# Depthwise convolution of 31 taps: 28 taps on TensorE, the three oldest on ScalarE, GpSimd and VectorE

### Which function is being tuned?

```python
def odd_mixer(h, w_in, dw_w, dw_b, ln_g, ln_b, w_out):
    proj = h @ w_in                                  # 1024 -> 3 * 1024
    a, b, gate = jnp.split(proj, [CONV_WIDTH, 2 * CONV_WIDTH], axis=-1)
    glu = a * jax.nn.sigmoid(b)
    conv = lax.conv_general_dilated(                 # depthwise, causal, CONV_K = 31 taps
        glu, dw_w.astype(glu.dtype), window_strides=(1,), padding=[(CONV_K - 1, 0)],
        dimension_numbers=('NWC', 'WIO', 'NWC'), feature_group_count=CONV_WIDTH)
    cf = conv.astype(jnp.float32) + dw_b.astype(jnp.float32)
    mu = jnp.mean(cf, axis=-1, keepdims=True)
    var = jnp.mean(jnp.square(cf - mu), axis=-1, keepdims=True)
    cn = (cf - mu) * lax.rsqrt(var + EPS) * ln_g.astype(jnp.float32) + ln_b.astype(jnp.float32)
    y = jax.nn.silu(cn).astype(h.dtype) * jax.nn.silu(gate)
    return y @ w_out
```

### Which lines change?

`TAP_STEPS` goes from 8 to 7, so that a part covers the 28 newest taps. For the three oldest, delays 30, 29 and 28, ScalarE writes three scaled and shifted copies of the gated tile (`old_products`), GpSimd adds the three into `OLD` (`old_taps`), and VectorE adds `OLD` to the tile behind its twelve adds; `cv_ready` is now raised by that last add. ScalarE's products of tile k stand at unit 2k+2 (tile 0: unit 3), ahead of the `last_phase` of tile k-1. The zero margins of the product buffers are written once.

```diff
--- before.py
+++ after.py
@@ -56,7 +56,9 @@
 
 FILL = {1: 0, 2: 1, 3: 2, 5: 3, 6: 4, 7: 5, 8: 6}
 TAP_PHASES = 4
-TAP_STEPS = 8
+TAP_STEPS = 7
+OLD_TAPS = CK - TAP_PHASES * TAP_STEPS
+DELAY = CK - OLD_TAPS
 HEAD = TAP_PHASES * (TAP_STEPS - 1)
 GPW = S + HEAD
 CONV_AFTER = {2 * k + 4: k for k in range(KT)}
@@ -260,6 +262,10 @@
         LSQ = at("ln_sq", [P, 2, S], F32, A3 + 33728)
         GT3 = at("gate3", [P, KT, S], F32, A3 + 57344)
         TW = at("tap_w", [P, 4, 2, TAP_STEPS, P], F32R, AR + 16384)
+        OLD = at("old_taps", [P, 2, S], F32, AR + 16384 + 28672)
+        OLDP01 = at("old_tap_products", [P, 2, S], F32, A3 + 37824)
+        OLDP2 = at("old_tap_product2", [P, S], F32, A3 + 54208)
+        OLDP = (OLDP01[:, 0, :], OLDP01[:, 1, :], OLDP2[:, :])
         ABUF = at("a_buf", [P, 4, S], F32, A3 + 41920)
         CT = at("c_t", [P, 2, S], F32, A3 + 50112)
         REST = at("x_by_token", [P, NB, D], F32, A3)
@@ -323,6 +329,8 @@
         qd_ready = sem("qd_ready")
         so_filled, o_ready, s_ready = sem("so_filled"), sem("gdn_o_ready"), sem("state_ready")
         gate_done, head_gated = sem("gate_silu"), sem("head_gated")
+        old_made, old_summed = sem("old_taps_products"), sem("old_taps_summed")
+        old_half = sem("old_taps_first_sum")
         ff_conv, ff_silu = sem("ff_conv"), sem("ff_silu")
         sc_filled, sc_ready, p_exp, p_ready = (sem("scores_filled"), sem("scores_max"),
                                                sem("probs_exp"), sem("probs_ready"))
@@ -582,10 +590,12 @@
                     gp.wait_ge(tap_parts, 4 + r)
                     nc.gpsimd.tensor_tensor(EYE32[:, :], EYE32[:, :], IDENT[:, 32 * r:32 * r + 32], ADD) \
                         .then_inc(tap_parts, 1)
+                for i in range(OLD_TAPS):
+                    nc.gpsimd.memset(OLDP[i][:, 0:CK - 1 - i], 0.0).then_inc(tap_parts, 1)
                 gp.wait_ge(tap_rounded, 1)
                 nc.gpsimd.tensor_tensor(DCWL[:, 1:32, :], DCW[:, :, :], f32(DCWH[:, 1:32, :]), SUB) \
                     .then_inc(tap_parts, 1)
-                gp.wait_ge(tap_parts, 9)
+                gp.wait_ge(tap_parts, 12)
 
             def tap_weights(k, parts=(0, 1)):
 
@@ -599,9 +609,11 @@
                 for part in parts:
                     taps = (DCWH, DCWL)[part]
                     w = TW0[:, part, :, :] if k == 0 else TW[:, k % 4, part, :, :]
+                    first, n = 1 + OLD_TAPS, TAP_PHASES * TAP_STEPS
                     nc.gpsimd.tensor_tensor(w.rearrange("p j (q c) -> p (j q) c", c=32),
-                                            EYE32[:, :].unsqueeze(1).broadcast_to([P, 32, 32]),
-                                            f32(taps[:, :, k]).unsqueeze(2).broadcast_to([P, 32, 32]), MUL) \
+                                            EYE32[:, :].unsqueeze(1).broadcast_to([P, n, 32]),
+                                            f32(taps[:, first:first + n, k]).unsqueeze(2)
+                                            .broadcast_to([P, n, 32]), MUL) \
                         .then_inc(tapw_ready, 1)
 
             def add_square(i):
@@ -611,6 +623,16 @@
                     gp.wait_ge(acc5_ready, i - 1)
                 nc.gpsimd.tensor_tensor(ACC[:, :], SQ5[:, 0, :] if i == 1 else ACC[:, :], SQ5[:, i, :], ADD) \
                     .then_inc(acc5_ready, 1)
+
+            def old_taps(k):
+
+                gp.wait_ge(old_made, OLD_TAPS * (k + 1))
+                if k >= 2:
+                    gp.wait_ge(cv_ready, k - 1)
+                d = OLD[:, k % 2, DELAY:S]
+                nc.gpsimd.tensor_tensor(d, OLDP[0][:, DELAY:S], OLDP[1][:, DELAY:S], ADD).then_inc(old_half, 1)
+                gp.wait_ge(old_half, k + 1)
+                nc.gpsimd.tensor_tensor(d, d, OLDP[2][:, DELAY:S], ADD).then_inc(old_summed, 1)
 
             squares_added_at = {U7 + 1: (1, 2, 3), U7 + 3: (4, 5, 6, 7)}
             tap_weights_at = {U7 + 4: 1, U7 + 5: 2, U7 + 6: 3, U7 + 7: 4, U7 + 9: 5, U7 + 11: 6, U7 + 13: 7}
@@ -625,6 +647,8 @@
                     add_square(i)
                 if u in tap_weights_at:
                     tap_weights(tap_weights_at[u])
+                if 0 <= u - U7 - 4 < 2 * KT and (u - U7) % 2 == 0:
+                    old_taps((u - U7 - 4) // 2)
 
 
 
@@ -1089,10 +1113,20 @@
                 b = ABUF[:, (2 * k + 1) % 4, :]
                 nc.scalar.activation(b, b, ACT.Sigmoid).then_inc(sig_done, 1)
                 act.wait_ge(glu_ready, k + 1)
-                act.wait_ge(tap_parts, 9)
+                act.wait_ge(tap_parts, 12)
                 if k >= 2:
                     act.wait_ge(cv_filled, k - 1)
                 nc.scalar.activation(GH[:, k % 2, HEAD:], GLU[:, k % 2, :], ACT.Copy).then_inc(g_hi, 1)
+
+            def old_products(k):
+
+                act.wait_ge(tap_parts, 12)
+                if k >= 1:
+                    act.wait_ge(old_summed, k)
+                for i in range(OLD_TAPS):
+                    late = CK - 1 - i
+                    nc.scalar.activation(OLDP[i][:, late:S], GLU[:, k % 2, 0:S - late], ACT.Copy,
+                                         scale=DCW[:, i, k:k + 1]).then_inc(old_made, 1)
 
             def gate_silu(n):
 
@@ -1138,6 +1172,10 @@
                         gate_silu(n - 1)
                 if n >= 2:
                     split_hi(2 * u + 4)
+                if n == 3:
+                    old_products(0)
+                elif n >= 4 and n % 2 == 0 and n // 2 - 1 < KT:
+                    old_products(n // 2 - 1)
                 if n in CONV_AFTER:
                     last_phase(CONV_AFTER[n])
                 for k in SQUARES_AT.get(n, ()):
@@ -1750,11 +1788,12 @@
                 if k >= 2:
                     dve.wait_ge(g_hi, k - 1)
                     dve.wait_ge(g_lo, k - 1)
+                    dve.wait_ge(old_made, OLD_TAPS * (k - 1))
                 v.tensor_tensor(GLU[:, k % 2, :], ABUF[:, 2 * k % 4, :], ABUF[:, (2 * k + 1) % 4, :], MUL) \
                     .then_inc(glu_ready, 1)
                 dve.wait_ge(glu_ready, k + 1)
                 dve.wait_ge(g_hi, k + 1)
-                dve.wait_ge(tap_parts, 9)
+                dve.wait_ge(tap_parts, 12)
                 if k >= 2:
                     dve.wait_ge(cv_filled, k - 1)
                 v.tensor_tensor(GL[:, k % 2, HEAD:], GLU[:, k % 2, :], f32(GH[:, k % 2, HEAD:]), SUB) \
@@ -1772,11 +1811,12 @@
                             dve.wait_ge(dchain, steps[0] - 3)
                         y = CV[32 * r:32 * r + 32, k, late_by:S]
                         ins = v.tensor_tensor(y, PS[32 * q:32 * q + 32, 4 + r, 0:S - late_by], y, ADD)
-                        if q == 0 and r == 3:
-                            ins.then_inc(cv_ready, 1)
-                        else:
-                            ins.then_inc(dchain, 1)
-                            steps[0] += 1
+                        ins.then_inc(dchain, 1)
+                        steps[0] += 1
+                dve.wait_ge(dchain, steps[0])
+                dve.wait_ge(old_summed, k + 1)
+                y = CV[:, k, DELAY:S]
+                v.tensor_tensor(y, y, OLD[:, k % 2, DELAY:S], ADD).then_inc(cv_ready, 1)
 
             def center(k):
 
```

### What did one profiled run look like?

One profiled execution on the slowest core, in us unless ns is written; L12 is line 12 of the kernel. 1 busy time (PEld: TensorE's weight loads), 2 busy tenths in 40 slices (PEclk: granted clock), 3 DMA queues, 4 the chain that ended last, 5 costly groups with the idle time before them and its releaser, 6 DMA issues.

```text
span 1103.1 us, 16146 instructions
## 1 busy us (share of the span) xinstructions
PE 1083.9 (98%) x5882; PEld 876.1 (79%) x5882; DVE 671.5 (61%) x971; ACT 456.3 (41%) x801; POOL 499.8 (45%) x375
## 2 busy tenths in 40 slices
PE   8999989999999999999999999999999999999997
PEld 7788768788788888888888888877778778888786
DVE  6876776516766666666641222548754757986863
ACT  6335312255744333333333334345464543243663
POOL 5444632132455444444444445433347686632451
PEclk9999989999999999999999999999999999999999
DMA  9954612151223323232322325322115222212222
GB/s 245 136 86 72 81 40 40 37 134 59 77 89 102 114 76 114 76 114 76 114 73 99 105 79 151 115 77 78 39 51 141 54 80 78 77 40 78 77 77 77
DMA packets 101722, 97.29 MB, mean 88 GB/s; under 512 B 4896, under 2 KB 95776, under 8 KB 101280
## 3 DMA queue, kind: packets, MB, share of 16 engines
q1 hardware_dynamic: 101232, 95.71, 31.9%
q10 hardware_dynamic: 432, 0.79, 0.2%
HBM read 94.38 MB, written 2.10 MB: 87 GB/s over the span
## 4 chain that ended last, share of the span: by engine, by line
PE 88%; DVE 7%; ACT 2%; issue 2%; DMA 0%; POOL 0%; POOLq 0%; DVEq 0%; SPq 0%; ACTq 0%
PE ps L1930 25%; PE ps L1932 25%; PE ps L1931 25%; PE ps L2467 4%; DVE x_a L1232 1%; PE ps L2134 1%; DVE acc L1243 1%; DVE conv L1774 1%; PE ps L2402 1%; PE ps L2413 1%; DVE tt L1344 1%; ACT x_a L677 1%; PE ps L2390 1%; PE ps L2184 1%; PE ps L2169 0%
## 5 line engine op out<-in xcount | busy, mean ns | idle before, releaser
L539 POOL TENSOR_TENSOR w_lo<-raw,w_hi 128x512 fp32r<-128x512 f32 (+1 forms) x330 | 446.9, 1364 | 573.6 <-ACT w_hi L660 573.2
L660 ACT ACTIVATE w_hi<-raw 128x512 fp32r<-128x512 f32 (+1 forms) x330 | 201.4, 621 | 260.7 <-PE ps L1932 249.4
L1930 PE MATMUL ps<-x_a,w_hi 128*128 128x512 f32 x624 | 253.3, 406 | 10.2 <-DVE scratch L1300 3.5
L1932 PE MATMUL ps<-x_a,w_lo 128*128 128x512 f32 x624 | 245.0, 393 | 0.0
L1931 PE MATMUL ps<-x_a,w_hi 128*128 128x512 f32 x624 | 244.7, 392 | 0.0
L1930 PE MATMUL ps<-x_b,w_hi 128*128 128x512 f32 x416 | 162.5, 391 | 0.1
L1932 PE MATMUL ps<-x_b,w_lo 128*128 128x512 f32 x416 | 161.9, 389 | 0.0
L1931 PE MATMUL ps<-x_b,w_hi 128*128 128x512 f32 x416 | 161.9, 389 | 0.0
L1930 PEld LDWEIGHTS ps<-x_a,w_hi 128*128 128x128 f32 x624 | 118.1, 189 | 44.7 <-issue 9.1
L1931 PEld LDWEIGHTS ps<-x_a,w_hi 128*128 128x128 f32 x624 | 118.3, 190 | 25.1 <-issue 2.2
L1932 PEld LDWEIGHTS ps<-x_a,w_lo 128*128 128x128 f32 x624 | 118.0, 189 | 25.4
(11 more groups left out here) (349 smaller groups left out, 1502.5 us busy)
## 6 DMA issues: line engine op xcount, KB each, us to landing
raw<-in_w_up SPq DMA_DIRECT2D x44, 512.0 KB, 4.0
raw<-in_w_in SPq DMA_DIRECT2D x31, 512.0 KB, 8.0
raw<-in_c_w_in SPq DMA_DIRECT2D x24, 512.0 KB, 4.6
raw<-in_a_w_in SPq DMA_DIRECT2D x18, 512.0 KB, 4.5
raw<-in_w_down SPq DMA_DIRECT2D x16, 512.0 KB, 3.9
raw<-in_w_out SPq DMA_DIRECT2D x8, 512.0 KB, 4.0
raw<-in_c_w_out SPq DMA_DIRECT2D x8, 512.0 KB, 4.2
raw<-in_w_down SPq DMA_DIRECT2D x8, 384.0 KB, 3.3
```

Of the source, the lines that this page charges most:

```text
L539: nc.gpsimd.tensor_tensor(ring_half(WL, n), raw_half(n), f32(ring_half(WH, n)), SUB) \
L660: nc.scalar.activation(ring_half(WH, n), raw_half(n), ACT.Copy).then_inc(w_hi, 1)
L1930: mm(out, w_hi_, x_hi_, start=first, stop=False)
L1932: return mm(out, w_lo_, x_hi_, start=False, stop=last)
```

### How long did it take before?

| | before |
|---|---|
| median of 3 runs | 1103.23 us (1103.13 to 1104.79) |
| span of the profiled execution | 1103.1 us |
| TensorE busy | 1083.9 us (98%) |
| VectorE busy | 671.5 us (61%) |
| ScalarE busy | 456.3 us (41%) |
| GpSimd busy | 499.8 us (45%) |
| mean granted clock of TensorE | 0.994 |

### What happened to the run time?

The kernel now needs 0.61% more time.

| | before | after |
|---|---|---|
| median (runs side by side) | 1103.93 us (1101.89 to 1104.79, 6 runs) | 1108.85 us (1106.3 to 1111.2, 6 runs) |
| ratio, 95% interval | | 1.0061 [1.0044, 1.0077] |
| span of the profiled execution (its own time) | 1103.1 us | 1104.4 us (1106.3) |
| first convolution part starts | 894.60 | 889.21 |
| last convolution part ends | 1019.25 | 1020.04 |

What follows compares the result with a forecast made beforehand. The prediction took a per-tile loop through ScalarE and VectorE to bound the convolution stage: last part ending 5.6 us later, plus 0.8 us up to the layer-norm sums, +6.4 us in all, giving 1109.6 us (range 1105.5 to 1112.5).

Steps and rivals of the forecast that it cites:

- The saving: TensorE's convolution parts: each takes 5.04 us in place of 5.76, 0.72 less, or 5.8 us over eight.
- The loop: Per-tile loop through ScalarE and VectorE: 14.75 + 0.75 + 1.75 + 0.65 = 17.9 us, longer than TensorE's new 16.15.
- The turn of tile 3: VectorE's first add of tile 3 to its first add of tile 4: claimed to take 18.1 us.
- The start of tile 3: VectorE's first add of tile 3, behind the three centerings: put at 957.3, where it was 953.89 before.
- GpSimd has idle time for its two adds: GpSimd in the convolution stage: its two new adds fit its idle time and add nothing to the sum.
- The tail: Last part's end to the layer-norm sums, VectorE's path of 11.38 us: the added add lengthens it by 0.8.
- The other side: Convolution stage: ScalarE does the products in its waits, TensorE sets the pace, 1098.2 us; chance of faster 0.07.

### Why was the prediction right, and where its steps missed?

It said 1109.6 us (1105.5 to 1112.5), 6.4 us slower, with a chance of 0.87 for slower. Measured were 1108.85 us and a ratio of 1.0061; the stage from the first convolution part to the layer-norm sums grew by 6.90 us in the traces. The mechanism was the right one; that the sum came so close was in part luck, as two of its terms were off in opposite directions (below). A part is TensorE's work on the convolution of one tile of 128 channels, 0 to 7; a turn is the time from VectorE's first add of one tile to its first add of the next.

**Main cause.** The time of the stage is no longer set by TensorE but by a loop through VectorE and ScalarE that repeats for each tile of 128 channels: VectorE's twelve adds, centering and sums, eviction, ScalarE's sigmoid, VectorE's gating, ScalarE's high part and weight copy, ScalarE's copy of the next tile's last phase, adds again. The change puts three ScalarE products (1.87 us from first to last end) and one VectorE add (0.78 us mean) into it, and GpSimd's new adds shift work that stretches VectorE's operations. A turn of 17.83 us (tile 4 to 5) stands against 16.16 of TensorE, which stalls ahead of the parts for 5.6 us in four waits. Most of the loss arises a little earlier: the turns of tiles 2 and 3 grew from 19.06 and 15.86 us to 21.32 and 19.84, by 6.2 us together. Each piece was shown to count by taking it away: without VectorE's add the kernel was level with before (1.0000); without GpSimd's adds 1.0032; without ScalarE's products 1.0021; with the products only moved behind the phase copy 1.0036; with all three gone 0.9947, the whole gain of the dropped tap step. In the traces the three single removals shorten the stage by 6.1, 3.2 and 4.1 us (VectorE's add, GpSimd's adds, ScalarE's products), all three together by 12.4. So the pieces don't simply add up; that each only counts once the loop is longer than TensorE's turn fits this but was not tested by itself.

**The saving.** Predicted: a part takes 5.04 us, which saves 5.8 us over eight. Measured 5.06 us (889.21 to 894.27), and with 28 taps on TensorE and nothing added the stage was 5.50 us shorter.

**The loop.** Predicted turns of 17.9 and 17.1 us for tiles 4 and 5; measured 17.83 and 17.07. That length was read from the trace before, with the new work added: 14.75 us between VectorE's first add and the end of ScalarE's weight copy, although ScalarE was busy for just 46.98 us of 124.5 and VectorE for 97.92. Neither busy share warned of it; the 1.13 us for which ScalarE's phase copy had waited for TensorE in the kernel before did. The Trainium skill, Perfetto Trace Analysis, Identifying the Most-Contended Engine, says to optimize the engine of highest occupancy first, and for TensorE to judge the headroom by useful FLOPs and weight loads and not by matmul busy time. For the kernel before, the one with 28 taps and nothing else agrees with the first half, as TensorE, busy throughout the stage, gave back all of the work removed. In the changed kernel TensorE still has the largest busy time (123.16 of 130.84 us) and no longer sets the pace, so here the measured waits decide and not the occupancy.

**The turn of tile 3, which was mis-sized.** Predicted 18.1 us, measured 19.84. The centering took 2.04 us and the first sum of squares 2.23, against 0.75 and 0.69 at this tile in the kernel without GpSimd's adds. In the kernel before they took 1.77 and 0.68, so it is the square that grew. Timeline of VectorE before:

```profile
962.53 1.77 DVE L1785 SCALAR_TENSOR_TENSOR conv<-conv,params,c_t 128x512 f32<-128x512 f32 x1
964.23 0.68 DVE L1802 TENSOR_TENSOR sq<-ln_sq 128x512 f32<-128x512 f32 x1
```

After, GpSimd makes tap weights beside both:

```profile
959.48 2.17 POOL L613 TENSOR_TENSOR tap_w<-eye,tap_hi 128x896 fp32r<-128x896 f32 x1
961.61 2.19 POOL L613 TENSOR_TENSOR tap_w<-eye,tap_lo 128x896 fp32r<-128x896 f32 x1
```

**The start of tile 3, mis-sized the other way.** The prediction put the first add of tile 3 at 957.3, 62.7 us behind the first part; it came 61.5 us behind it (950.75 - 889.21). These 1.2 us nearly made good the 1.7 us of the turn, and that was luck.

**"GpSimd has idle time for its two adds" was no reason to leave them out.** The prediction priced GpSimd's two adds at nothing. GpSimd had the time, and yet they cost some 3 us: without them the stage was 3.2 us shorter and the ratio 1.0032 in place of 1.0061, though the intervals of the two ratios overlap. In that kernel, which has everything else that the prediction priced, the stage was 3.70 us longer than before and not 6.4: tile 3 began 60.6 us behind the first part, 2.1 less than predicted, and the turns behind it took 17.97, 17.73 and 16.94 us, 0.1 to 0.2 less each. So a start of tile 3 that was put too late hid a cost that was left out. What counts is which VectorE operation GpSimd's work falls on. The twelve adds of PSUM and SBUF took 8.52 to 8.54 us in every kernel; the added add of two SBUF tiles 0.66 us with GpSimd idle, and up to 2.21 beside its tap weights. The Trainium skill, SBUF — State Buffer, Who interferes with whom, says that a VectorE instruction with two SBUF inputs contends with a GpSimd instruction that reads SBUF, and one with at most one SBUF input, outside the 2-port perf modes, does not; these two measurements agree.

**The tail.** Predicted +0.8 us from the end of the last part to the layer-norm sums; measured 12.19 against 11.47 us, +0.7. In all +6.4 us was predicted, against 6.9 in the traces and 6.7 by the ratio of the runs.

**The other side** was that ScalarE takes up its products in its waits and TensorE keeps the pace, 1098.2 us. With the products moved behind ScalarE's phase copy, out of VectorE's way, the kernel was still 0.36% slower than before: VectorE then bounds the stage by itself (turns of 17.40 and 16.63 us). With GpSimd's adds left out besides, it was level with before (0.9995). A time of 1098.2 us would have been a ratio of 0.995; no kernel with the added VectorE add came near it.

Open: no kernel had VectorE's add alone, so how the 6.1 us that its removal gave back split between its own length and the overlap with GpSimd is not separated.

### What carries over to other kernels?

When TensorE is 100% busy in a stage, find the next longest loop through the other engines in program order and compare its turn with TensorE's, before giving them TensorE's work: here there was 1.1 us of slack on a 16.9 us turn, and the loop got 2.6 us while TensorE's turn lost 0.7. Put added work behind, not ahead of, the operation that releases the loop (here worth 2.7 us of the stage in the traces, as VectorE alone was nearly as slow), and count an operation that frees a shared buffer once per turn. Work for a third engine isn't free because that engine is idle: see what VectorE reads from SBUF at that time.

### What did the runs show of the hardware?

**A stall of TensorE cost clock as well.** After the idle 2.49 and 2.15 us ahead of parts 4 and 5 the granted clock fell. The profile after, TensorE by stretches (us, busy, granted clock, DMA share, GB/s):

```profile
957.70:960.20 2.50, 0.01 (x3) 0.97 0.00 0
960.20:963.60 3.40, 3.40 (x32) 0.52 0.87 278
963.60:966.70 3.10, 3.10 (x56) 1.00 0.13 39
...
1014.20:1015.00 0.80, 0.02 (x4) 1.00 0.00 0
1015.00:1020.00 5.00, 5.00 (x84) 1.00 0.65 212
```

0.52 is nearly the lower level, 1.2 of 2.4 GHz, and the part took 6.56 us instead of 5.06; the 0.79 us ahead of part 7 left the clock at 1.00, and its part at 5.06. With other edits, waits of 1.2 to 1.74 us ahead of a part left the part at its full-clock length too, and waits of 3.42 and 3.48 us did not (6.6 and 7.5 us). The Trainium skill, TensorE: Matmul & The Clock Gate, What's actually happening, says that by default, when TensorE is idle, its clock gate passes only half of the pulses, and that activity lifts this; the level agrees, though the rows show it in the busy 3.4 us behind the idle time (0.52) and not in the idle time itself (0.97). In the changed kernel the slow parts lay off the path, since ScalarE reached the phase copy at 969.98, 3.2 us after part 4 had ended at 966.7. In the kernel without ScalarE's three products the slow part did not lie off the path: part 4 took 7.5 us behind a stall of 3.48, and VectorE's next adds waited 0.91 us for its copy.

**Later GpSimd work made VectorE busier.** The same operations of VectorE (141 in each), first part to the end of the last, took 104.54 us in the change and 110.77 with the products moved, which makes GpSimd's adds start later.
